# Adding the forget bias of the attention scores by a matmul instead of by VectorE

**Profiler page.** The page is one execution under the profiler, slowest core; times in us unless marked ns, Lnnn a source line. Parts: engine busy times, 40 slices in busy tenths (PEclk is TensorE's granted clock), DMA queues, the critical chain, the costliest instruction groups (busy, mean ns, idle before and its releaser), DMA issues.

```text
span 1661.6 us, 27207 instructions
## 1 busy us (share of the span) xinstructions
PE 1641.6 (99%) x9356; PEld 1426.6 (86%) x9356; DVE 1117.1 (67%) x1324; ACT 895.9 (54%) x1145; POOL 54.9 (3%) x57
## 2 busy tenths in 40 slices
PE   7999999999999999999999999999999999999998
PEld 6888888888888888888888888888888888888887
DVE  6977677678847566575666777777777777544443
ACT  6766567466644544545455555555555555434332
POOL 0010112000000000000001000000000000000000
PEclk9999999999999999999999999999999999999999
DMA  8544456553555555555565555555555655655653
GB/s 301 195 151 162 150 172 200 188 167 126 177 185 185 191 187 190 189 189 190 177 192 189 176 190 200 189 179 189 192 178 185 202 189 186 201 197 196 202 195 102
DMA packets 85833, 307.37 MB, mean 185 GB/s; under 512 B 9944, under 2 KB 11232, under 8 KB 85664
## 3 DMA queue, kind: packets, MB, share of 16 engines
q1 hardware_dynamic: 84672, 302.89, 55.0%
q0 software_dynamic: 1120, 3.94, 0.8%
HBM read 304.69 MB, written 2.11 MB: 185 GB/s over the span
## 4 chain that ended last, share of the span: by engine, by line
PE 94%; DVE 2%; issue 2%; ACT 1%; DMA 1%; SPq 0%; POOL 0%; ACTq 0%; DVEq 0%; POOLq 0%
PE psG L315 91%; PE psM L315 2%; DVE fox_rstd L910 1%; DVE W L885 1%; DMA mem_raw<-memT 0%; ACT W L554 0%; DMA lru_rg<-w_rg 0%; PE psM L406 0%; ACT fox_rstd L593 0%; DVE fox_S L938 0%; DVE stat L941 0%; DVE fox_q_n L926 0%; ACT L554 0%; ACT fox_S L583 0%; ACT fox_S L605 0%
## 5 line engine op out<-in xcount | busy, mean ns | idle before, releaser
L315 PE MATMUL psG<-X,W 128*128 128x512 f32 (+1 forms) x5632 | 993.2, 338 | 0.0
L315 PEld LDWEIGHTS psG<-X,W 128*128 128x128 f32 x5632 | 860.4, 188 | 128.1 <-issue 2.4
L885 DVE TENSOR_TENSOR W<-raw,W 128x1024 fp32r<-128x1024 f32 x567 | 687.8, 1227 | 314.9 <-ACT W L554 312.2
L554 ACT ACTIVATE W<-raw 128x1024 fp32r<-128x1024 f32 x567 | 591.2, 1054 | 318.7 <-PE psG L315 314.6
L315 PE MATMUL psG<-hidden,W 128*128 128x512 f32 (+1 forms) x1408 | 245.4, 337 | 0.0
L315 PEld LDWEIGHTS psG<-hidden,W 128*128 128x128 f32 x1408 | 214.0, 188 | 31.3
L562 ACT ACTIVATE low<-psG 128x512 f32<-128x512 f32 x140 | 83.8, 598 | 224.6 <-PE psG L315 224.6
L315 PE MATMUL psG<-Y,W 128*128 x768 | 134.4, 337 | 0.0
L315 PEld LDWEIGHTS psG<-Y,W 128*128 128x128 f32 x768 | 117.0, 188 | 17.1
L1300 DVE SCALAR_TENSOR_TENSOR up_c<-up_pad,par_sb,up_c 128x256 f32<-128x256 f32 x176 | 77.5, 482 | 42.3 <-ACT up_c L829 36.3
L315 PE MATMUL psG<-merged,W 128*128 128x512 f32 (+1 forms) x512 | 89.3, 337 | 0.0
(11 more groups left out here) (185 smaller groups left out, 672.5 us busy)
## 6 DMA issues: line engine op xcount, KB each, us to landing
raw<-w_units SPq DMA_DIRECT2D x567, 512.0 KB, 3.4
xs<-xT SPq DMA_DIRECT2D x4, 512.0 KB, 9.8
outT<-xs POOLq DMA_DIRECT2D x7, 256.0 KB, 3.6
mem_raw<-memT SPq DMA_DIRECT2D x3, 512.0 KB, 9.0
lru_rg<-w_rg POOLq DMA_DIRECT2D x8, 128.0 KB, 4.3
c_all<-c_rows POOLq DMA_DIRECT2D x1, 1024.0 KB, 8.8
mem_raw<-memT SPq DMA_DIRECT2D x4, 128.0 KB, 2.5
raw<-w_units SPq DMA_DIRECT2D x2, 256.0 KB, 3.2
```

Of the source, the lines that this page charges most:

```text
L315: return nc.tensor.matmul(*a, skip_group_check=True, **kw)
L554: nc.scalar.activation(W[:, s, :, 0], raw[:, s], ACT.Copy).then_inc(hi_done, 1)
L885: V.tensor_tensor(W[:, s, :, 1], raw[:, s], f32(W[:, s, :, 0]), ALU.subtract).then_inc(lo_done, 1)
```

**Old kernel.**

| | us |
|---|---|
| median of 3 executions | 1662.82 |
| their range | 1662.7 to 1663.26 |
| the profiled execution, own time | 1663.26 |
| its span in the trace | 1661.6 |
| TensorE matmul busy (PE) | 1641.6 (99%) |
| weight load busy (PEld, overlaps PE) | 1426.6 (86%) |
| VectorE busy (DVE) | 1117.1 (67%) |
| ScalarE busy (ACT) | 895.9 (54%) |
| GpSimd busy (POOL) | 54.9 (3%) |

**Reference program.**

```python
log_f = jax.nn.log_sigmoid(ff.astype(jnp.float32) + b_f.astype(jnp.float32)).transpose(0, 2, 1)

def forgetting_attention(q, k, v, log_f):          # 8 heads, 256 positions, d = 128
    c = jnp.cumsum(log_f, axis=-1)
    ...
        logits = jnp.einsum('bhqd,bhkd->bhqk', q_i, k) * scale
        logits = logits + c_i[..., None] - c[:, :, None, :]
        mask = key_pos[None, :] <= query_pos[:, None]
        p = jax.nn.softmax(jnp.where(mask, logits, -jnp.inf), axis=-1)
        return jnp.einsum('bhqk,bhkd->bhqd', p.astype(v.dtype), v)
```

**Modification.** The copy of `c` to all partitions through DRAM and the two `key_bias` additions are gone. GpSimd makes two operands of 40 rows instead: `rhs_c`, for each head a copy of the rows `c` in which all but that head's row are multiplied by 0 (and a row of the second set of eight, from row 32 on, is set to 1), and `lhs_c`, with ones or `c` in the rows that meet them. After each score matmul TensorE runs a second one, `lhs_c` times `rhs_c` of the head, that accumulates onto the same PSUM region, and VectorE adds the plain mask. The second matmul has 40 rows, and the address of its right side depends on the instance. VectorE waits for the fourth instance's scores before it writes the third gate group, whose buffer overlaps `rhs_c`.

```diff
         "dve": ["low", "z", "abs", "one_plus", "is_one", "minus_one", "inverse", "ratio", "ratio1",
-                "log1p", "log_f", "c", "bias0", "bias1"],
-        "pool": [],
+                "log1p", "log_f", "c"],
+        "pool": ["columns"],
...
+        lhs_c = sb("lhs_c", [HR, T], T0 + 4 * KB)
...
-        c_rows = nc.dram_tensor("c_rows", (8, T), F32, kind="Internal").ap()
-        c_all = sb("c_all", [P, 8, T], 96 * KB)
-        key_bias = sb("key_bias", [P, 8, CW], G_0)
+        rhs_c = sb("rhs_c", [HR, 8, T], G_0 + 4 * KB)
...
                 def scores():
                     side_waits(dve=side_count(kind, m, "dve", "normed"))
+                    if kind == "fox":
+                        side_waits(pool=side_count("decay", 0, "pool", "columns"))
                     for qt in range(2):
                         qs = slice(qt * P, qt * P + P)
                         if kind == "fox":
                             keys = slice(0, qt * P + P)
                             for h in range(2):
                                 dst = psM[:, 2 + h, 0:P] if qt == 0 else psM[:, 2 + h, P:CW]
-                                ins = mm(dst, A["q_n"][:, h, qs], A["k_n"][:, h, keys], start=True, stop=True)
+                                mm(dst, A["q_n"][:, h, qs], A["k_n"][:, h, keys], start=True, stop=False)
+
+                                ins = mm(dst, lhs_c[:, qs], rhs_c[:, bass.ds(m * 2 + h, 1), keys].rearrange("p a t -> p (a t)"),
+                                         start=False, stop=True)
...
-                    bias = key_bias[:, bass.ds(m * 2 + h, 1)].rearrange("p a t -> p (a t)")
-                    done(V.tensor_tensor(S, psM[:, 2 + h, 0:CW], bias, ALU.add))
+                    done(V.tensor_tensor(S, psM[:, 2 + h, 0:CW], mask[:], ALU.add))
...
-            def decay_bias0(kind, m):
-                dve.wait_ge(c_in, 16)
-                dve.wait_ge(const_in, 48)
-                rows = mask[:, 0:P].rearrange("p (a t) -> p a t", a=1).to_broadcast([P, 8, P])
-                done(V.tensor_tensor(key_bias[:, :, 0:P], rows, c_all[:, :, 0:P], ALU.subtract))
-
-            def decay_bias1(kind, m):
-                rows = mask[:, P:CW].rearrange("p (a t) -> p a t", a=1).to_broadcast([P, 8, T])
-                done(V.tensor_tensor(key_bias[:, :, P:CW], rows, c_all[:], ALU.subtract))
...
-                        "decay": {5: [decay_z], 7: [decay_one_plus], 8: [decay_inverse], 9: [decay_c], 14: [decay_bias0], 15: [decay_bias1]}}
+                        "decay": {5: [decay_z], 7: [decay_one_plus], 8: [decay_inverse], 9: [decay_c]}}
...
+                        if first and n == 2:
+
+                            dve.wait_ge(side["pe"], side_count("fox", 3, "pe", "scores"))
...
             wait(dve=side_count("decay", 0, "dve", "c"))
-            G.dma_start(c_rows, dec["u"][0:8]).then_inc(c_out, 16)
-            pool.wait_ge(c_out, 16)
-            G.dma_start(c_all[:], c_rows.rearrange("(a h) t -> a h t", a=1).to_broadcast([P, 8, T])).then_inc(c_in, 16)
+            for h in range(8):
+                G.tensor_scalar(rhs_c[:, h], dec["u"][:], rows_sel[0:HR, h:h + 1], ident[0:HR, 32 + h:33 + h], ALU.mult, ALU.add)
+            done(G.tensor_scalar(lhs_c[:], dec["u"][:], rows_sel[0:HR, 8:9], rows_sel[0:HR, 9:10], ALU.mult, ALU.add))
             for m in range(4):
                 stage_values("fox", m)
```

More of the change, by code:

```diff
@@ L234, in hybrid_layer_kernel @@
         lam_act, lam_dve = sem("lam_act"), sem("lam_dve")
-        c_out, c_in = sem("c_out"), sem("c_in")
         lru_conv0, lru_taps = sem("lru_conv0"), sem("lru_taps")
```

**Effect.** Run time went up by 0.53%.

The change made the kernel slower: 1672.48 us (median of 4 executions, 1671.65 to 1672.94) against 1663.03 us, a ratio of 1.0053 with a 95% interval of 1.0042 to 1.0064. That is 9.45 us more, beyond the forecast range. All 36 fast executions of the changed kernel on record have a median of 1671.94 us, 8.9 us more; one further execution took 5781.02 us and is left out.

A forecast was written before the change was run, and what follows sets the result against it. TensorE was taken to bound the kernel where the change acts: +4.5 us for the added matmuls, -1.7 for filled waits, +0.2 for addresses. Predicted 1665.8 us, range 1663.8 to 1668.0.

The forecast's parts named there:

- within 0.2%: Whole kernel: time within 0.2% of the kernel before, chance 0.57; faster by more 0.05, slower by more 0.38.
- TensorE bounds this stretch, and what is added to its queue is paid: From 340 to 450 us TensorE is the bound; the added score matmuls, +4.5 us, are all on the path.
- The work taken off VectorE and off the DMA returns nothing, and GpSimd's operations hold up nobody: Near 330 us, removing additions (1.2, 2.3 us) and a 1.1 us DMA wait gains nothing; GpSimd's nine operations start early enough.
- The second set of matmuls costs as much as the first: In each of four attention instances the bias matmuls hold TensorE another 1.13 us, +4.5 us in all.
- The waits ahead of the transposes are filled: Added matmuls fill TensorE's waits for VectorE's weights in three of four instances: -1.7 us; the fourth pays in full.
- Addresses that depend on the instance: In the added matmuls, addresses that depend on the attention instance add 0.2 us.
- The strongest way to a clear slowdown: VectorE's read follows later scores, waits stay unfilled, all 4.5 us remain: 1667.5 us; slower by over 0.2% had chance 0.38.
- the forecast's +2.8 us: Four attention instances: +4.5 us for added matmuls less 1.7 us of filled waits, before 0.2 us for addresses.

**Why the prediction was wrong.**

The kernel went from 1663.03 to 1672.48 us, where 1665.8 was forecast, with "within 0.2%" as the likeliest outcome. The main cause: the bias matmuls have 40 rows and stand one by one between score matmuls of 128 rows, and TensorE loses time at each change between the two. The same kernel with the bias operand padded by zeros to 128 rows took 1665.39 us, with 96 rows 1664.99, and with 64 rows 1672.51. The scores of one instance took 4.08 us with 40 or 64 rows and 2.44 with 96 or 128, so the changes cost 1.64 us in each of four instances. Over the stretch of TensorE's timeline that holds all four instances, 8.94 us were lost: 104.96 - 98.71 = 6.25 us by the changes (98.71 is the stretch with 128 rows), and 98.71 - 96.02 = 2.69 us by the added matmuls themselves, less the waits that they filled.

- **TensorE bounds this stretch, and what is added to its queue is paid.** Right. With the bias matmuls left out, and all the rest of the change kept, the kernel took 1662.87 us against 1662.96.
- **The work taken off VectorE and off the DMA returns nothing, and GpSimd's operations hold up nobody.** Right as far as the same run can tell, which shows the two together. The reason given for it was that VectorE's splits wait for ScalarE; from 290 to 470 us before the change they did:

```profile
L885 DVE TENSOR_TENSOR W<-raw,W 128x1024 fp32r<-128x1024 f32 x55 | 66.3, 1227 | 25.8 <-ACT W L554 25.8
```

  (after the second bar: idle time ahead, and what ended it). GpSimd finished `lhs_c` at about 330.5 us, and the first scores began at 357.23.
- **The second set of matmuls costs as much as the first, 1.13 us an instance and 4.5 us in all, because columns and weight loads are as many.** This step failed. The set cost 4.08 - 1.13 = 2.95 us an instance, 11.8 us in all: 2.44 - 1.13 = 1.31 for the matmuls and 1.64 for eight changes of rows. Even the matmuls were put 0.18 us too low, because the projection starts that much earlier behind the last of the old four than another score matmul would. The rest was not in the sum at all. The step looked at columns and loads and not at what stands next to what. The weight loads show it: the loads of the 40 rows are about as long as the others (0.184 us in the median, 0.190 with 128 rows), but they no longer run under the matmul in front. Next to a matmul of 128 rows, a load of 40 began together with its own matmul, and before it the loader sat idle, for 0.33 us where the matmul in front had 256 columns. The old score matmuls pay as well, since each follows one of 40 rows.
- **The waits ahead of the transposes are filled and give 1.7 us back.** The mechanism was right, the size too small. The four instances lost 11.8 us in the scores but the whole stretch only 104.96 - 96.02 = 8.94, so 2.9 us came back. From the start of the projections behind the scores to the transposes TensorE took 6.79, 6.33, 6.33 and 5.89 us before and 5.69 in each instance after, 2.6 us less in sum; the transposes themselves took 0.06 us less each. The 1.7 is the idle time of the matmuls; the loader's own row for the transposes before the change shows more:

```profile
L406 PEld LDWEIGHTS psM<-ident,fox_S 128*128 128x128 f32 x24 | 2.6, 141 | 2.4 <-DVE fox_S L952 2.4
```

  After the change it is 0.0. The fourth instance, said to have nothing to give, gave about 0.2 us.
- **Addresses that depend on the instance add 0.2 us.** No sign of it. The fourth instance stands outside the loop, with fixed addresses, and its scores took 4.07 us (447.76 to 451.83).
- **The strongest way to a clear slowdown: VectorE's read follows the later scores and the waits stay.** The slowdown came, but not this way. VectorE did wait for the later scores, by 0.35 us in the first instance, and TensorE came to the transposes later still.

With the price per set that was measured and the forecast's own 1.7, the sum would have been 4 x 2.95 - 1.7 = 10.1 us against 9.45 measured. With an operand of 128 rows the forecast's +2.8 us was near: that kernel took 2.4 us more than before, and its stretch 2.69 us. That is partly luck, as two errors cancel there: the matmuls cost 4 x 1.31 = 5.2 us and not 4.5, and 2.5 us came back and not 1.7.

No row tells how the array comes to cost this. The Trainium skill (TensorEngine Tiling (Array Packing), section Tiling Modes) lists arrays of 128, 64 or 32 rows and says that "Changing tiling mode (not just tile) drains the TensorE". The traces agree: 40 and 64 rows cost the same, 96 and 128 rows nothing, and fewer changes cost less (4.08 us for the scores with eight, 2.83 and 2.91 with two, 2.44 with none). That the drain is what the profile shows as late weight loads is the reading that fits; no row names it. The price of a single change is the same in every order. Against the stretch of 98.71 us without changes it is (104.96 - 98.71) / 32 = 0.20 us where the kinds alternate, with eight changes in each of four instances, and (100.34 - 98.71) / 8 and (100.28 - 98.71) / 8, again 0.20 us, where they stand in groups, with two.

The Trainium skill (TensorE: Matmul & The Clock Gate, section LDWEIGHTS (loading the stationary operand)) also says that a weight load takes its time from its columns and not from its rows. The trace agrees with 0.184 us for 40 rows and 0.190 for 128, both of 128 columns. It is true of the load, and it was the wrong ground for the price of the matmuls around it.

**What to carry to other kernels.**

Before a small matmul is put between large ones, compare the rows of its operand with those of its neighbours: here 40 or 64 rows next to 128 cost 0.20 us at each change, and zero rows up to 96 made that vanish for two clearings (1.8 and 0.3 us) on GpSimd, which is busy for 4% of the time. If padding is not possible, put the small matmuls side by side: with two changes an instance in place of eight the kernel took 1666.76 us in place of 1672.48. None of these forms beat the kernel before: even with 96 rows, at 1664.99 us against 1662.96, the added matmuls cost more on the busy TensorE than the work that they replace, whose removal alone saved nothing.

The time from the first matmul of a set to the next kind of work is no safe price for a second set: here it read 1.13 us, and a second set of the same form cost 1.31. A wait that an addition will fill is sized from the row of the weight loads as well as from that of the matmuls.

**What was not expected of the hardware.**

Four float32 score matmuls of 128 rows (two with 128 columns, two with 256) took 1.13 us, and adding four of 40 rows between them brought the whole to 4.08 us, 3.6 times as long for twice the columns. More rows were faster: padded with zeros to 64 rows it was still 4.08 us, to 96 rows 2.44. Yet matmuls of 40 rows next to each other start as close together as those of 128 (0.22 us at 256 columns): the time goes at the changes between the two.
